# First prompt group: tile 0 through all 16 peer sets before tile 1, four units relayed on chip, first gathers reordered

**Profiler page.** The page is one execution under the profiler, slowest core; times in us unless marked ns, Lnnn a source line. Parts: engine busy times, 40 slices in busy tenths (PEclk is TensorE's granted clock), DMA queues, the critical chain, the costliest instruction groups (busy, mean ns, idle before and its releaser), DMA issues.

```text
span 3939.0 us, 45399 instructions
## 1 busy us (share of the span) xinstructions
PE 3059.3 (78%) x13427; PEld 1599.2 (41%) x13427; DVE 2569.2 (65%) x6348; ACT 1184.4 (30%) x2987; POOL 2444.8 (62%) x2196
## 2 busy tenths in 40 slices
PE   8998879968787799884887787788878876756245
PEld 5775344434334444341343443344434433523001
DVE  2327886654767766654877777787778877544653
ACT  2212232210243311211454445444454444010100
POOL 0005567764765676765766676676767766657775
PEclk9999879988997799997998999898999998766568
DMA  6558989999999999998999998999999999999998
GB/s 218 139 177 300 344 315 404 414 414 353 375 387 337 337 409 414 412 414 333 374 339 363 352 377 316 350 357 366 343 336 358 386 361 365 393 396 374 372 383 334
DMA packets 434391, 1387.39 MB, mean 352 GB/s; under 512 B 60953, under 2 KB 119290, under 8 KB 429730
## 3 DMA queue, kind: packets, MB, share of 16 engines
q0 software_dynamic: 313344, 1140.99, 76.0%
q1 hardware_dynamic: 120802, 243.49, 17.4%
HBM read 1354.17 MB, written 30.11 MB: 351 GB/s over the span
## 4 chain that ended last, share of the span: by engine, by line
PE 32%; DVE 18%; issue 14%; POOL 12%; DMA 8%; ACT 6%; another core or an unknown queue 5%; DVEq 4%; SPq 1%; ACTq 1%; POOLq 0%
POOL arena L1818 12%; DVE arena L1934 6%; PE ps L2141 6%; PE ps L1889 5%; PE ps L865 3%; DMA arena<-in_peer_u,arena 3%; PE ps L1105 2%; DVE arena L2297 2%; DMA arena<-in_peer_v,arena 2%; PE ps L1198 2%; ACT arena L1970 2%; PE ps L815 2%; DMA arena<-in_w_peer 1%; ACT arena L1903 1%
## 5 line engine op out<-in xcount | busy, mean ns | idle before, releaser
L1818 POOL DMA_INDIRECT arena<-in_peer_u,arena x1088 | 1221.3, 1122 | 786.9 <-issue 337.4
L1818 POOL DMA_INDIRECT arena<-in_peer_v,arena x1088 | 1222.0, 1123 | 671.5 <-PE ps L1889 324.8
L1934 DVE CUSTOM_DVE_ANT_0 arena<-arena 128x1024 f32<-128x1024 f32 x1088 | 1312.0, 1221 | 312.3 <-DMA arena<-in_peer_u,arena 225.2
L1889 PE MATMUL ps<-arena 128*32 128x512 f32 x4352 | 667.0, 691 | 249.1 <-DMA arena<-in_peer_v,arena 199.8
L2141 PE MATMUL ps<-arena 128*128 128x512 f32 x1056 | 568.8, 664 | 72.9 <-issue 49.4
L1889 PEld LDWEIGHTS ps<-arena 128*32 128x32 f32 x4352 | 139.5, 120 | 626.7 <-issue 612.5
L2297 DVE TENSOR_REDUCE arena<-arena 128x8 f32<-128x512 f32 x264 | 180.6, 684 | 186.2 <-ACT arena L2236 117.1
L2141 PEld LDWEIGHTS ps<-arena 128*128 128x128 f32 x1056 | 197.6, 208 | 249.7 <-issue 243.4
L1198 PE MATMUL ps<-arena 128*128 128x384 f32 (+2 forms) x896 | 251.9, 434 | 56.6 <-DMA arena<-in_w_peer 42.3
L2236 ACT ACTIVATE arena<-ps 128x512 f32<-128x512 f32 x264 | 157.9, 598 | 406.2 <-PE ps L2141 251.1
L1970 ACT ACTIVATE arena<-const,arena 128x32 f32<-128x32 f32 x1088 | 237.6, 308 | 131.5 <-DVE arena L1956 114.9
(11 more groups left out here) (232 smaller groups left out, 3782.9 us busy)
## 6 DMA issues: line engine op xcount, KB each, us to landing
arena<-in_w_peer SPq DMA_DIRECT2D x64, 576.0 KB
arena<-in_w_merge SPq DMA_DIRECT2D x24, 1536.0 KB
arena<-in_cache SPq DMA_DIRECT2D x256, 144.0 KB
arena<-in_peer_u,arena POOLq DMA_INDIRECT x1088
arena<-in_peer_v,arena POOLq DMA_INDIRECT x1088
arena<-in_w_front SPq DMA_DIRECT2D x33, 512.0 KB
arena<-in_w_out SPq DMA_DIRECT2D x24, 512.0 KB
arena<-s_dram SPq DMA_DIRECT2D x68, 128.0 KB
```

The lines of the kernel that those rows point to most:

```text
L1818: self.nc.gpsimd.indirect_dma_start(out=ring[:, slot, :], out_offset=None, in_=self.I[table], in_offset=bass.IndirectOffsetOnAxis(ap=self. ...
L1889: mm = self.nc.tensor.matmul(self.acc[32 * j:32 * j + 32, n, :], self.diag[:, (q0 + j) // 16 % DIAGS, (q0 + j) % 16, :], self.v_ring[:, (q ...
L1934: self.nc.vector.tensor_tensor_reduce(out=u, in0=u, in1=self.xrep[jg % self.XBUF], scale=1.0, scalar=0.0, op0=ALU.mult, op1=ALU.add, accum ...
```

**Old kernel.**

- time, median of 3 (lowest, highest): 3950.29 us (3935.77, 3971.48)
- profiled execution, its span: 3940.82 us, 3939.0 us
- busy: PE, DVE, ACT, POOL: 3059.3, 2569.2, 1184.4, 2444.8 us
- indirect gathers (queue q0): 1140.99 MB, 76.0% of the 16 DMA engines
- DMA from 650 us to the end: share 0.97, 370 GB/s
- peer set loads: 576.0 KB each, 64 of them

**Reference program.**

```python
q = einsum('nd,de->ne', xt, peer_w_q).reshape(n_tok, 8, 2, 128)
s = einsum('nhpd,hpkd->nhpk', q, peer_keys)          # 8 heads x 2 halves = 16 "peer sets"
s_top, i_top = top_k(s, 16)
cand = s_top[:, :, 0, :, None] + s_top[:, :, 1, None, :]      # 16 x 16
best, pos = top_k(cand, 16); expert = ids at pos; gate = softmax(best)
u = peer_u[expert]; v = peer_v[expert]               # rows of 1024 float32, 128 a token
a = gelu(einsum('td,ted->te', xk, u))
out = einsum('te,ted->td', gate * a, v)
```

**Patch.** The first group's steps were: sets 0-7 for tile 0, sets 0-7 for tile 1, sets 8-15 for both tiles (24 steps). They become 32 steps of one tile each: sets 0-15 for tile 0, then sets 8-15, then sets 0-7 for tile 1. Sets 0-7 are loaded a second time for the last eight steps, into a ring of three buffers outside the gather rings. ScalarE copies all scores of this group; those of the first eight steps go in four pieces straight into the layout of the first four units, without HBM. VectorE routes these units one after the other. GpSimd's first gather waits for 8 score steps instead of 15 and the first unit; the first 12 `v` gathers stand after 10 `u` gathers instead of 12, those of units 0-2 ahead of those of unit 3.

```diff
-            self.steps = [(j, 0, 1) for j in range(H)] + [(j, 1, tiles) for j in range(H)] + [(j, 0, tiles) for j in range(H, 2 * H)]
+            self.steps = [(j, 0, 1) for j in range(2 * H)] + [(j, 1, 2) for j in range(H, 2 * H)] + [(j, 1, 2) for j in range(H)]
...
+    def load_again(self, sp, j):
+        sp.dma_start(self.p_ring(j % 3), self.I["w_peer"][j]).then_inc(self.p_in[j % 3], 16)
...
+        sp.wait_ge(self.q_done, 1)
+        for j in range(3):
+            self.load_again(sp, j)
+        self.begin(main, following)
+        for x in range(4, 16):
+            for again, step in {12: [(3, 25)], 13: [(4, 26), (5, 27)], 14: [(6, 28), (7, 29)]}.get(x, []):
+                sp.wait_ge(self.k_done, step)
+                self.load_again(sp, again)
             self.store_scores(sp, g, x)
...
+            if g.first and e:
+                self.copy_scores(act, g, e - 1)
+            if g.first and e in (13, 17, 21, 25):
+                self.rt.softmax(act, (13, 17, 21, 25).index(e))
...
+    def copy_scores(self, act, g, e):
+        s, (j, lo, hi), x = self.nc.scalar, g.steps[e], e // 2
+        act.wait_ge(self.k_done, e + 1)
+        src = self.ps[:, self.key_bank(g, e), lo * P:hi * P]
+        if e < H:
+            i = j // 2
+            for q in range(4):
+                last = s.activation(self.rt.first[q][32 * i:32 * i + 32, j % 2, :], src[32 * q:32 * q + 32, :], ACT.Copy)
+        else:
+            if e == H:
+                act.wait_ge(self.rows_stored, 32)
+            if e % 2 == 0 and x >= 6:
+                act.wait_ge(self.stored[x % 2], 64 * (x // 2 - 2))
+            last = s.activation(self.score_rows(g, x % 2)[:, 0, e % 2, :], src, ACT.Copy)
+        last.then_inc(self.k_out, 1)
...
+        if g.first:
+            main.to(0).wait_ge(self.k_out, H)
+            for u in range(4):
+                self.rt.top_eight(main.to(0), u)
+                self.rt.top_sixteen()
+                self.rt.pairs()
+                self.rt.experts(main.to(0), u)
+            return
...
                 if k == 0:
-                    pool.wait_ge(self.sets_used, H + 7)
+                    pool.wait_ge(self.sets_used, H)
...
-                if k == 12:
+                if k == 10:
                     pool.wait_ge(self.sets_used, 3 * H)
                     for q in range(VRING):
+                        if q % 4 < 3:
+                            self.gather_v(q)
+                    pool.wait_ge(self.rt.done, 4)
+                    for q in range(3, VRING, 4):
                         self.gather_v(q)
```

More of the change, by code:

```diff
@@ L247, in steps_before, with stores_before, peers_before @@
 def steps_before(i):
+    return 16 * i + (16 if i else 0)
+def stores_before(i):
     return 16 * i + (H if i else 0)
+def peers_before(r, i):
+    return 16 * ((6, 5, 5)[r] * i + ((3, 3, 2)[r] if i else 0))
 class Group:
@@ L261, in __init__ @@
         if self.first:
-            self.steps = [(j, 0, 1) for j in range(H)] + [(j, 1, tiles) for j in range(H)] + [(j, 0, tiles) for j in range(H, 2 * H)]
+            self.steps = [(j, 0, 1) for j in range(2 * H)] + [(j, 1, 2) for j in range(H, 2 * H)] + [(j, 1, 2) for j in range(H)]
         else:
             self.steps = [(j, 0, tiles) for j in range(2 * H)]
-        self.sets0 = steps_before(i)
+        self.sets0, self.stores0 = steps_before(i), stores_before(i)
         self.unit0 = H * tile0
@@ L362, in __init__ @@
         self.stored = [sem(f"g_stored{b}") for b in range(2)]
+        rt.first = [self.buf(11264 + 256 * q, 2, NK) for q in range(4)]
         self.rounds_before, n = {}, 0
@@ L763, in keep_first @@
                         sp.dma_start(self.ex.xrep[j][32 * i:32 * i + 32, :], env["xn2_dram"][32 * j:32 * j + 32, :]).then_inc(self.ex.x0_in, 16)
-        for x in range(len(g.steps) // 2):
-            self.store_scores(sp, g, x)
[L766 to L772, removed]
+        sp.wait_ge(self.q_done, 1)
[6 more added lines that the diff above has]
+                self.load_again(sp, again)
+            self.store_scores(sp, g, x)
         for b in range(2):
-            sp.wait_ge(self.stored[b], 16 * len(g.steps))
+            sp.wait_ge(self.stored[b], 16 * stores_before(1))
     def keep_scores(self, main, g):
@@ L788, in keep_scores @@
                 for b in range(2):
-                    sp.wait_ge(self.stored[b], 16 * g.sets0 + 128)
+                    sp.wait_ge(self.stored[b], 16 * g.stores0 + 128)
         sp = main.to(g.after("s_end", 1))
         for b in range(2):
-            sp.wait_ge(self.stored[b], 16 * (g.sets0 + 16))
+            sp.wait_ge(self.stored[b], 16 * (g.stores0 + 16))
     def tensor(self, main, g):
@@ L1167, in pe_scores, with item @@
         xn2T = self.xn2T(g)
+        def item(e):
+            j = g.steps[e][0]
+            return self.p_ring(j % 3) if g.first and e >= 3 * H else self.p_item(g, j)
         def keys(pe, e):
@@ L1175, in keys @@
             for q in range(lo, hi):
-                last = t.matmul(ps[:, self.key_bank(g, e), q * P:(q + 1) * P], self.qb(g, e % 2)[:, q * P:(q + 1) * P], self.p_item(g, j)[:, 8, :],
+                last = t.matmul(ps[:, self.key_bank(g, e), q * P:(q + 1) * P], self.qb(g, e % 2)[:, q * P:(q + 1) * P], item(e)[:, 8, :],
                                 start=True, stop=True)
@@ L1184, in pe_scores @@
                 self.turn_rows(pe, g, 1)
-            if g.first and e in (0, 8):
+            if g.first and e in (0, 2 * H):
                 pe.wait_ge(self.tp_out, 1 if e == 0 else 2)
@@ L1191, in pe_scores @@
             if not g.first:
-                pe.wait_ge(self.p_in[j % 3], 16 * ((6, 5, 5)[j % 3] * g.i + j // 3 + 1))
+                pe.wait_ge(self.p_in[j % 3], peers_before(j % 3, g.i) + 16 * (j // 3 + 1))
             elif e == 0:
@@ L1195, in pe_scores @@
                     pe.wait_ge(self.p_in[r], 16 * (6, 5, 5)[r])
+            elif e >= 3 * H:
+                pe.wait_ge(self.p_in[j % 3], 16 * ((6, 5, 5)[j % 3] + j // 3 + 1))
             for k in range(KD):
                 pe = main.to(g.at(f"s{e}", k / (KD + 1)))
-                last = t.matmul(ps[:, 2 + e % 2, lo * P:hi * P], self.p_item(g, j)[:, k, :], xn2T[:, k, lo * P:hi * P], start=k == 0, stop=k == KD - 1)
+                last = t.matmul(ps[:, 2 + e % 2, lo * P:hi * P], item(e)[:, k, :], xn2T[:, k, lo * P:hi * P], start=k == 0, stop=k == KD - 1)
             last.then_inc(self.q_done, 1)
@@ L1416, in act_scores @@
             s.activation(self.qb(g, e % 2)[:, lo * P:hi * P], ps[:, 2 + e % 2, lo * P:hi * P], ACT.Copy).then_inc(self.q_out, 1)
-            if g.first and e in (14, 18, 20, 22):
-                self.rt.softmax(act, (14, 18, 20, 22).index(e))
+            if g.first and e:
[3 more added lines that the diff above has]
+        if g.first:
+            self.copy_scores(act, g, len(g.steps) - 1)
+    def copy_scores(self, act, g, e):
[13 more added lines that the diff above has]
+        last.then_inc(self.k_out, 1)
     def vector(self, main, g):
@@ L1629, in dve_scores @@
     def dve_scores(self, main, g):
-        v, ps, rt = self.nc.vector, self.ps, self.rt
+        v, ps = self.nc.vector, self.ps
+        if g.first:
+            main.to(0).wait_ge(self.k_out, H)
[5 more added lines that the diff above has]
+            return
         for e, (j, lo, hi) in enumerate(g.steps):
@@ L1633, in dve_scores @@
             dve = main.to(g.after(f"s{e + 1}" if e + 1 < len(g.steps) else "s_end"))
[L1634 to L1642, removed]
             dve.wait_ge(self.k_done, n + 1)
-            if g.first and e in (0, 16):
-                dve.wait_ge(self.rows_stored, 32 if e == 0 else 64)
-            elif e == 0:
+            if e == 0:
                 dve.wait_ge(self.rows_stored, 32 * (g.tile0 + g.tiles))
-            if e % 2 == 0 and (g.i or x >= 2):
-                dve.wait_ge(self.stored[x % 2], 16 * g.sets0 + 64 * (x // 2))
+            if e % 2 == 0:
+                dve.wait_ge(self.stored[x % 2], 16 * g.stores0 + 64 * (x // 2))
             v.tensor_copy(self.score_rows(g, x % 2)[:, 0:hi - lo, e % 2, :],
@@ L1697, in top_eight @@
         v = self.nc.vector
-        dve.wait_ge(self.s_in, u * 16 + 16)
+        s = self.first[u] if u < 4 else self.s
+        if u >= 4:
+            dve.wait_ge(self.s_in, 16 * (u - 3))
         for p in range(2):
-            v.max(out=self.top[:, p, 0:8], in_=self.s[:, p, :])
+            v.max(out=self.top[:, p, 0:8], in_=s[:, p, :])
         v.drain()
         for p in range(2):
-            v.max_index(out=self.topi[:, p, 0:8], in_max=self.top[:, p, 0:8], in_values=self.s[:, p, :])
-            v.match_replace(out=self.s2[:, p, :], in_to_replace=self.top[:, p, 0:8], in_values=self.s[:, p, :], imm_value=LOWEST)
+            v.max_index(out=self.topi[:, p, 0:8], in_max=self.top[:, p, 0:8], in_values=s[:, p, :])
+            v.match_replace(out=self.s2[:, p, :], in_to_replace=self.top[:, p, 0:8], in_values=s[:, p, :], imm_value=LOWEST)
```

(6 more changed lines are left out.)

**Forecast.** The prediction took the DMA engines as the bound after the first group (97% busy from 650 us). About 17 us gained, less 13 us of bytes and a few us for the later second group, gave 3944 us, range 3918 to 3968 us.

**After the run.** The kernel now needs 0.7% more time.

The changed kernel took 3977.55 us (median), the kernel before 3949.19 us beside it: ratio 1.007, 95% interval 1.0053 to 1.0086. It is slower, by about 28 us. The profiled execution took 3967.95 us, its span 3966.2 us, against 3939.0 us.

The account below looks back on a forecast made before the run.

Parts of the forecast that it names:

- the sum: Whole kernel: about 17 us gained, 13 us of bytes, a few us for the later second group; at most some 10 us better.
- what comes earlier: First group: four units routed by 281, 290, 300 and 310 us, first gather some 13 us earlier, v gathers near 303 us.
- idle DMA time: Around the score steps, 270 to 330 us: about 27 of 60 us idle, 15 to 18 us of these filled.
- perhaps 5 us: VectorE's second-group work, at 337.4 us before, starts perhaps 5 us later; expert products behind it in program order wait too.
- the waits of the last score steps: Last five reloads, ring of three: TensorE meets about three waits of some 5 us; last score step ends around 333 us.
- 13 us for the bytes: Second loads of eight sets: 4.7 MB at 370 GB/s cost 12.7 us of DMA work.
- The way to a slower end that I named: Reloads queue behind gathers for 10 us each, second group starts 20 us late, nothing makes it up: 3968 us.

**Why the prediction was wrong.**

I forecast 3944 us, no change within 1%; the median was 3977.55 us, 0.7% slower and above the range. Within 1% was right, the sum was not.

**Main cause.** The second group started late, and the lateness reached the end. Its first work on VectorE began at 358.16 us instead of 337.42 us; 2.05 of these 20.7 us the traced execution was late already at its first score step, 18.7 us are the change's. When 22.54 us of matmuls alone were put into the kernel before at this place, without any other transfer, the group started 22.5 us later against that step, and the kernel took 3973.52 us, ratio 1.0067 against 1.007 for the change. What made the group late is the burst of 12 gathers of v, which starts at 305 us, before the score steps are done: with these gathers put behind the last score step alone, the group started at 336.58 us and the ratio fell to 1.0029 (1.0001 to 1.0057). The 0.3% that is left there, and with it some of the change's 28 us, the start does not explain; the cause of that rest stays open.

**Right in part: what comes earlier.** The four units were to be routed without interruption at about 9.5 us each, by 310 us, the first gather 13 us earlier. The second and third were routed in 9.2 us each; the first took 11.3 us and the fourth 15.0 us, as both waited for ScalarE's exponential, the fourth 5.28 us long, behind the ScalarE copy that the burst held up; it was done at 317.7 us. The first gather came 9.2 us earlier, and that of v 28.2 us.

**Wrong: that idle DMA time is the measure here.** I counted 15 to 18 us of idle DMA time as filled between 270 and 330 us, and made that a gain of 17 us. So much was filled (idle 11.6 us, before 27.2 us): the engines were full from 310 to 330 us (share 1.01, before 0.53). But they lay idle from 330 to 360 us (0.34, before 0.90), and the gain was gone. GpSimd started no gather in these 30 us: the rings of gathered rows were full, and the products that empty them stand in program order behind the second group's first work. Only four products ran before it. What sets the pace at this place is that chain: score steps, then TensorE's sums, then VectorE; the DMA engines are the limit later. I had named this chain and charged it "perhaps 5 us": that is the term that was mis-sized; it measured 18.7 us.

**Wrong in size: the waits of the last score steps.** I expected three waits of some 5 us for the sets loaded a second time, and the end of the steps at 333 us. These waits were 12.9 us in all, near the 15 us. But two steps ahead of them were held up as well while the burst ran (ScalarE idle for 10.6 us and, waiting for its copy, TensorE for 7.47 us), though their sets had long landed. With the five late loads left out, TensorE still stood for 8.00 us at this place. And after the idle time TensorE ran at the lower of its two clock levels (granted 0.50, 1.2 GHz, from 318 to 330 us), so that a step took 3.75 us instead of 1.95 us. The steps ended at 348.5 us.

**Not shown: 13 us for the bytes.** The 4.7 MB had all landed by 345 us, and from 345 to 360 us the DMA engines were nearly idle (share 0.06). A loss of the same size is there when no byte is added and the group is late. With the five loads left out (four units are then routed by other scores) and the gathers of v late, the group started at 325.80 us and the ratio was 0.9989 (0.996 to 1.0018). But that run changed the start and the bytes together, and with all 4.7 MB and the group at its old start the ratio was still 1.0029: the bytes are not needed for the loss, and a smaller price of theirs is neither shown nor ruled out.

**The way to a slower end that I named** came nearest: reloads behind the gathers, the second group 20 us late, nothing makes it up, 3968 us. The lateness was there, though not by the 10 us for each reload that I gave (the longest such wait was 7.2 us); the two steps held up ahead of them and the lower clock made up the rest. I gave it too little weight, because I had set the gain of the early gathers against it, which cannot be had where the products wait for the group.

That the loads are held up by gathers from another engine's queue fits what the Trainium skill says (DMA: Bandwidth & Descriptors, section "Issuing engines are not separate DMA queues"): transfers of all issuing engines share the same 16 DMA engines and interleave. The trace agrees: one set took 6.96 us from its issue at 323.26 us, under the gathers, to its landing, and another 3.77 us at 337.85 us, when the DMA share had fallen (0.17 from 336 to 338 us).

**What to carry to other kernels.**

Before you credit an earlier transfer, follow its consumer in program order: data that fills a ring early is worth nothing when the instruction that empties the ring stands behind a chain that has become later. A burst that fills all DMA engines belongs behind the last step of such a chain, not beside it; here moving 12 gathers by 22 us, from 305 to 327 us, brought the group back to its old start and the ratio from 1.007 to 1.0029. To price a delay, put the delay alone into the old kernel: 22.54 us of idle matmuls told the cost without any theory of the transfers. And before two traces are compared, line them up at a step that the change does not touch: here executions were up to 4.75 us apart before the first score step.

**What I had not expected of the hardware.**

While the first gathers of v filled the DMA engines, ScalarE and TensorE stood for 7 to 11 us at steps whose sets had landed at 266 us, with nothing that the profile names as the releaser. By the program ScalarE's copy at 315.24 us waits for TensorE alone. The matmuls of its step are on record until 306.1 us, with modelled ends, yet the trace has TensorE's signal for them only at 315.22 us; for the next step it is 308.1 and 321.03 us (the signals are matched by their order). So it was TensorE's results, or the signal for them, that came 9 to 13 us late. It happened at the same steps with and without late loads (ScalarE 10.6 and 11.15 us), and not where the gathers of v came after the steps. What holds TensorE's signal back stays open: the runs tie it to the burst, but do not show how the burst acts.

TensorE's clock is part of the price of a wait: after 7.47 us without a matmul on record and a further wait of 7.22 us for a load, the same 16 matmuls took 3.75 us at a granted clock of 0.50, before it 1.95 us at 1.00.
